# An encoder block in split fp32r products: the norm's weights ride in the first x tile, ScalarE issues the second, and a tile's products run pass by pass

## The diff under test

Three things are changed. The norm's weights `ng` (128 x 8) are put ahead of the first x tile in one array, and one DMA brings both; their own DMA and semaphore are gone. ScalarE issues the DMA of the second x tile, right behind the first; SyncE did before. In `tile_group` and in OUT's first half a tile's 24 products (12 for a piece in OUT) run in three passes over the channels: high x high for all, then low x high, then high x low of the weights; before, the three products of a channel stood together. TensorE now waits for the high part of a weight piece at the start of a tile and for its low part only ahead of the third pass. In the first tiles of A and YA and in the last channel of the first three YB tiles, the first pass waits for the high part of the data, and the later ones for the low part. The two small products of the LayerNorm keep nearly their old places in the order.

```diff
-        ng = take(KT)
+        ng_x = take(KT + KT * KV)
+        x_at = at[0] - KT * KV
+        ng, xt = ng_x[:, 0:KT], ng_x[:, KT:].rearrange("p (k t) -> p k t", k=KT)
...
-                sp.dma_start(xt[:, k, :], xt_d[k]).then_inc(x_in[k], 16)
+                sp.dma_start(xt[:, k, :], xt_d[k - 1]).then_inc(x_in[k], 16)
...
-            sp.dma_start(ng, ng_d).then_inc(ng_in, 16)
-            load_x(1)
...
-            act.dma_start(xt[:, 0, :], xt_d[0]).then_inc(x_in[0], 16)
+            act.dma_start(ng_x[:, 0:KT + KV], x0_d).then_inc(x_in[0], 16)
+            act.dma_start(xt[:, 1, :], xt_d[0]).then_inc(x_in[1], 16)
...
-            act.wait_ge(ng_in, 16)
...
-            dve.wait_ge(ng_in, 16)
+            dve.wait_ge(x_in[0], 16)
...
                 if 0 in ks:
                     claim(what)
-                for k in ks:
-                    if ready is not None:
-                        pe.wait_ge(*ready(k))
-                    if (what[1], k) in asides:
-                        asides[what[1], k]()
-                    for xpart, wpart in PASSES:
+                    pe.wait_ge(w_hi, p + 1)
+                for n, (xpart, wpart) in enumerate(((0, 0), (1, 0), (0, 1))):
+                    if 0 in ks and wpart:
+                        pe.wait_ge(w_lo[p % NS], p // NS + 1)
+                    for k in ks:
+                        if ready is not None:
+                            pe.wait_ge(*ready(k, xpart))
+                        if (what[1], n, k) in asides:
+                            asides[what[1], n, k]()
                         mm = nc.tensor.matmul(out, ws[:, p % NS, wpart, k * P:(k + 1) * P], src[:, k, xpart, cols],
-                                              start=(k == 0 and xpart == 1), stop=(k == KT - 1 and (xpart, wpart) == (0, 0)))
+                                              start=(k == 0 and n == 0), stop=(k == KT - 1 and n == 2))
...
-                    tile_group(p, (name, i), h, CONV_COLS, (lambda k: (h_lo, k + 1)) if (name, i) == ("A", 0) else None)
+                    tile_group(p, (name, i), h, CONV_COLS, (lambda k, part: (h_lo if part else h_hi, k + 1)) if (name, i) == ("A", 0) else None)
...
-                tile_group(PIECE[("YB", m)], ("YB", m), tb, slice(0, OWN), lambda k: (tb_lo, k + 1), range(KT - 1, KT))
+                tile_group(PIECE[("YB", m)], ("YB", m), tb, slice(0, OWN), lambda k, part: (tb_lo if part else tb_hi, k + 1),
+                           range(KT - 1, KT))
             for m in range(3, KT):
-                weights(PIECE[("YB", m)])
                 tile_group(PIECE[("YB", m)], ("YB", m), tb, slice(0, OWN), None, range(KT),
-                           {(3, KT - 2): variances, (5, 1): spread_deviation})
+                           {(3, 2, 2): variances, (5, 0, 4): spread_deviation})
             for m in range(KT):
-                p = PIECE[("YA", m)]
-                weights(p)
-                tile_group(p, ("YA", m), ta, slice(0, OWN), (lambda k: (ta_lo, k // 2 + 1)) if m == 0 else None)
+                tile_group(PIECE[("YA", m)], ("YA", m), ta, slice(0, OWN),
+                           (lambda k, part: (ta_lo if part else ta_hi, k // 2 + 1)) if m == 0 else None)
...
-            for k in range(KT):
-
-                p = PIECE[("OUT", k // 2)]
-                if k % 2 == 0:
-                    weights(p)
-                pe.wait_ge(*bank_free(("YA", k)))
-                for t in range(2):
-                    mm = token_products(bank_of(("OUT", 0, t)), mg, k, t * P, P, p)
+            for q in range(VP):
+                p = PIECE[("OUT", q)]
+                pe.wait_ge(w_hi, p + 1)
+                for xpart, wpart in ((0, 0), (1, 0), (0, 1)):
+                    if wpart:
+                        pe.wait_ge(w_lo[p % NS], p // NS + 1)
+                    for k in (2 * q, 2 * q + 1):
+                        if xpart:
+                            pe.wait_ge(*bank_free(("YA", k)))
+                        else:
+                            pe.wait_ge(mg_hi, k + 1)
+                        for t in range(2):
+                            mm = nc.tensor.matmul(bank_of(("OUT", 0, t))[:], mg[:, k, xpart, t * P:(t + 1) * P],
+                                                  ws[:, p % NS, wpart, k % 2 * CH:(k % 2 + 1) * CH],
+                                                  start=(k == 0 and (xpart, wpart) == (0, 0)), stop=(k == KT - 1 and wpart == 1))
...
```

More of the change, by code:

```diff
@@ L195, with build @@
 PLAN = make_plan()
-def build(nc, xt_d, xo_d, w_d, ng_d, par_d, et_d, mask_d, fg_d, y_d):
+def build(nc, x0_d, xt_d, xo_d, w_d, par_d, et_d, mask_d, fg_d, y_d):
     with ExitStack() as ctx:
@@ L252, in build @@
         fg = take(D)
-        x_at = at[0]
-        xt = take(KT * KV).rearrange("p (k t) -> p k t", k=KT)
+        ng_x = take(KT + KT * KV)
+        x_at = at[0] - KT * KV
+        ng, xt = ng_x[:, 0:KT], ng_x[:, KT:].rearrange("p (k t) -> p k t", k=KT)
         end = at[0]
@@ L311, in build @@
         par_in, mask_in, fg_in = sem("par_in"), sem("mask_in"), sem("fg_in")
-        ng_in, w0_in, w0_hi, w0_lo = sem("ng_in"), sem("w0_in"), sem("w0_hi"), sem("w0_lo")
+        w0_in, w0_hi, w0_lo = sem("w0_in"), sem("w0_hi"), sem("w0_lo")
         et_in, v_in = [sem(f"et_in{b}") for b in range(2)], [sem(f"v_in{b}") for b in range(2)]
@@ L1306, in step @@
                 p = PIECE.get((name, i))
-                if p is not None:
-                    weights(p)
                 if name == "K":
@@ L1328, in branch_b_start @@
             def branch_b_start(m):
-                weights(PIECE[("YB", m)])
-                tile_group(PIECE[("YB", m)], ("YB", m), tb, slice(0, OWN), lambda k: (tb_lo, k + 1), range(KT - 1))
+                tile_group(PIECE[("YB", m)], ("YB", m), tb, slice(0, OWN), lambda k, part: (tb_lo, k + 1), range(KT - 1))
             step("A", 0, 0)
@@ L1369, in _ @@
             for m in range(KT):
-                p = PIECE[("YA", m)]
-                weights(p)
-                tile_group(p, ("YA", m), ta, slice(0, OWN), (lambda k: (ta_lo, k // 2 + 1)) if m == 0 else None)
+                tile_group(PIECE[("YA", m)], ("YA", m), ta, slice(0, OWN),
+                           (lambda k, part: (ta_lo if part else ta_hi, k // 2 + 1)) if m == 0 else None)
             for t in range(2):
                 claim(("OUT", 0, t))
-            for k in range(KT):
-                p = PIECE[("OUT", k // 2)]
-                if k % 2 == 0:
-                    weights(p)
-                pe.wait_ge(*bank_free(("YA", k)))
-                for t in range(2):
-                    mm = token_products(bank_of(("OUT", 0, t)), mg, k, t * P, P, p)
-                    if k == KT - 1:
-                        mm.then_inc(g_done, 1)
-                if k % 2 and k < KT - 1:
+            for q in range(VP):
[13 more added lines that the diff above has]
+                                                  start=(k == 0 and (xpart, wpart) == (0, 0)), stop=(k == KT - 1 and wpart == 1))
+                            if k == KT - 1 and wpart:
+                                mm.then_inc(g_done, 1)
+                if q < VP - 1:
@@ L1442 @@
     from concourse.bass_utils import run_bass_kernel_spmd
-    x = {"p": np.asarray(x_prompt)[0].reshape(-1, GRID, D), "s": np.asarray(x_sample)[0].reshape(-1, GRID, D)}
+    grids = {"p": np.asarray(x_prompt)[0].reshape(-1, GRID, D), "s": np.asarray(x_sample)[0].reshape(-1, GRID, D)}
     pieces = weight_pieces(*(np.asarray(w)[0] for w in (w_in, w_o_b, w_pw_a, w_out)))
@@ L1457 @@
             if r is not None:
-                own[n] = x[which][r]
+                own[n] = grids[which][r]
         own = own.reshape(KV, D)
-        in_maps.append({"xt": np.ascontiguousarray(own.T.reshape(KT, P, KV)), "xo": np.ascontiguousarray(own[OWN0:OWN0 + OWN]), "w": pieces, "ng": ng, "par": par,
+        x = np.ascontiguousarray(own.T.reshape(KT, P, KV))
+        in_maps.append({"x0": np.ascontiguousarray(np.concatenate([ng, x[0]], 1)), "xt": np.ascontiguousarray(x[1:]),
+                        "xo": np.ascontiguousarray(own[OWN0:OWN0 + OWN]), "w": pieces, "par": par,
                         "et": bias_table(np.asarray(rpb)[0], share), "mask": window_mask(share), "fg": fg})
```

## What the kernel has to compute

```python
h = _rmsnorm(x, norm_g)
proj = h @ w_in                       # 1024 x 9216
a_val, a_glu, z_a, q, k, v, z_b, g_logits = jnp.split(proj, ...)
y_a = (_conv_module(a_val, a_glu, dw_w, dw_b, ln_g, ln_b) * jax.nn.silu(z_a)) @ w_pw_a
attn = _neighbourhood_attention(q, k, v, rpb)      # 8 x 16 grid window, relative bias
y_b = (attn * jax.nn.silu(z_b)) @ w_o_b
gates = jax.nn.sigmoid(g_logits + b_gate)
merged = g_a * y_a + g_b * y_b
return x + merged @ w_out             # and a final RMSNorm
```

## Baseline

| what | value |
|---|---|
| time, median of 3 runs | 401.46 us (401.34 to 403.32) |
| profiled execution, its own time | 400.41 us |
| its span, slowest core (core 3) | 398.6 us |
| spans of the 8 cores | 395.7 to 398.6 us |
| PE busy | 382.9 us (96%), 2762 matmuls |
| DVE / ACT / POOL busy | 276.3 (69%) / 229.2 (58%) / 242.6 us (61%) |
| PE in `tile_group` (L1179) | 247.9 us for 1920 matmuls on `h` |
| PE in `token_products` on `h` (L1187) | 21.9 us for 96 matmuls of 512 columns |

### Its profile

One profiled execution on the slowest core, in us unless ns is written; L12 is line 12 of the kernel. 1 busy time (PEld: TensorE's weight loads), 2 busy tenths in 40 slices (PEclk: granted clock), 3 DMA queues, 4 the chain that ended last, 5 costly groups with the idle time before them and its releaser, 6 DMA issues.

```text
span 398.6 us, 7425 instructions; the slowest of 8 cores (395.7 to 398.6 us)
## 1 busy us (share of the span) xinstructions
PE 382.9 (96%) x2762; PEld 365.8 (92%) x2762; DVE 276.3 (69%) x650; ACT 229.2 (58%) x418; POOL 242.6 (61%) x136
## 2 busy tenths in 40 slices
PE   5999999999999999999999999999999899899993
PEld 5788888999999999999999999999999898899882
DVE  0697674787578767957858857858679576755653
ACT  3762565377458457548557547647645754754432
POOL 2248205566867967876776776786756549386301
PEclk9899999999999999999999999999999999999998
DMA  7976426549445436535544535544533335546612
GB/s 195 304 193 225 164 93 184 198 134 287 132 150 168 163 105 195 179 111 166 160 143 138 185 123 164 162 157 146 157 102 111 110 104 159 188 150 197 188 72 105
DMA packets 25283, 63.46 MB, mean 159 GB/s; under 512 B 2720, under 2 KB 9632, under 8 KB 25248
## 3 DMA queue, kind: packets, MB, share of 16 engines
q1 hardware_dynamic: 23504, 59.82, 47.9%
q10 hardware_dynamic: 1744, 3.18, 2.3%
HBM read 59.58 MB, written 3.41 MB: 158 GB/s over the span
## 4 chain that ended last, share of the span: by engine, by line
PE 82%; DVE 7%; ACT 4%; issue 3%; DMA 2%; POOLq 0%; POOL 0%; SPq 0%; DVEq 0%; ACTq 0%
PE pg L1179 57%; PE pg L1187 5%; PE pg L1232 5%; PE pa L1273 3%; PE pO L1296 3%; PE pa L1283 3%; DMA work<-ng 2%; DVE work L1080 2%; PE pa L1232 1%; PE pC L1187 1%; PE pa L1187 1%; ACT ws L568 1%; DVE pt L923 1%; DVE pC L860 1%; DVE work L1072 1%
## 5 line engine op out<-in xcount | busy, mean ns | idle before, releaser
L493 POOL TENSOR_TENSOR ws<-raw,ws 128x1024 fp32r<-128x1024 f32 x82 | 200.2, 2449 | 119.7 <-ACT ws L568 119.6
L1179 PE MATMUL pg<-h,ws 128*128 128x256 f32 (+2 forms) x1920 | 247.9, 288 | 1.4 <-DVE h L1100 1.4
L1179 PEld LDWEIGHTS pg<-h,ws 128*128 128x128 f32 x1920 | 243.0, 190 | 1.9 <-DVE h L1100 1.8
L568 ACT ACTIVATE ws<-raw 128x1024 fp32r<-128x1024 f32 x95 | 99.3, 1051 | 19.6 <-PE pa L1197 7.2
L860 DVE SCALAR_TENSOR_TENSOR pC<-work,pC 128x256 f32<-128x256 f32 x224 | 94.9, 482 | 0.7
L635 ACT ACTIVATE work<-work 128x288 f32<-128x288 f32 x32 | 17.1, 536 | 19.5 <-DVE work L915 19.5
L821 DVE TENSOR_TENSOR ws<-raw,ws 128x1024 fp32r<-128x1024 f32 x13 | 19.6, 1505 | 7.4 <-ACT ws L568 7.3
L1232 PE MATMUL pg<-ws,xg 128*128 128x512 f32 x72 | 21.9, 414 | 2.7 <-ACT xg L578 2.7
L1179 PE MATMUL pg<-xg,ws 128*128 128x256 f32 x168 | 21.5, 285 | 0.9 <-POOL ws L493 0.9
L1187 PE MATMUL pg<-ws,h 128*128 128x512 f32 x96 | 21.9, 389 | 0.0
L1179 PEld LDWEIGHTS pg<-xg,ws 128*128 128x128 f32 x168 | 20.6, 192 | 1.1 <-POOL ws L493 1.1
(11 more groups left out here) (140 smaller groups left out, 418.6 us busy)
## 6 DMA issues: line engine op xcount, KB each, us to landing
raw<-w SPq DMA_DIRECT2D x95, 512.0 KB, 4.2
work<-v_d SPq DMA_DIRECT2D x48, 60.0 KB
v_d<-work ACTq DMA_DIRECT2D x8, 256.0 KB, 2.4
work<-xt SPq DMA_DIRECT2D x7, 288.0 KB, 10.2
work<-et SPq DMA_DIRECT2D x8, 216.0 KB, 3.6
work<-xo SPq DMA_DIRECT2D x1, 1024.0 KB, 8.4
raw<-w SPq DMA_DIRECT2D x2, 256.0 KB, 6.7
work<-fg SPq DMA_DIRECT2D x1, 512.0 KB, 5.5
```

The source lines that it names most:

```text
L493: nc.gpsimd.tensor_tensor(ws[:, p % NS, 1, :], raw[:, p % NS, :], ws[:, p % NS, 0, :].bitcast(F32), ALU.subtract).then_inc(w_lo[p % NS], 1)
L568: nc.scalar.activation(ws[:, p % NS, 0, :], raw[:, p % NS, :], ACT.Copy).then_inc(w_hi, 1)
L1179: mm = nc.tensor.matmul(out, ws[:, p % NS, wpart, k * P:(k + 1) * P], src[:, k, xpart, cols], start=(k == 0 and xpart == 1), stop=(k == KT ...
```

## Forecast, written ahead of the run

TensorE was taken as the bound, busy for 382.9 of 398.6 us. The terms -0.3 + 0.0 + 0.8 + 0.1 = +0.6 us, less some tenths possibly, gave 401.8 us, between 399.7 and 403.2 us.

## Timing with the edit

Slower: a run takes 0.8% more time than it did.

| what | before | after |
|---|---|---|
| time, median of 7 runs each | 401.46 us (400.62 to 403.32) | 404.62 us (404.17 to 405.67) |
| ratio, 95% interval | | 1.008 [1.005, 1.011] |
| profiled execution, its own time | 400.41 us | 404.34 us |
| spans of the 8 cores | 395.7 to 398.6 us | 399.2 to 402.6 us |
| mean granted clock of the cores | 0.991 to 0.998 | 0.982 to 0.994 |

The change made the kernel slower by 0.8%, 3.2 us. In the profiled executions no core got off: even the fastest core of the changed kernel, with 399.2 us, is slower than the slowest of before.

A forecast was written before the change was run, and what follows sets the result against it.

The forecast's parts named there:

- TensorE's pace stays the same, the change can only move waits: Whole kernel: number and shapes of TensorE's products stay, no change of their pace from the new order; only waits move.
- In YB the wait for the low part of the weights goes, and the wait for VectorE grows by as much: 0.0 us: YB's fourth tile: the 0.86 us wait for GpSimd's low part goes, the variance product's 0.68 us wait grows equally: 0.0 us.
- YA's first tile leaves 18 products behind the last wait instead of 12: +0.8 us: YA's first tile: the first pass needs all high parts, ready at 348.48 us; 6 more products remain, 0.13 us each: +0.8 us.
- The +0.1 us for the spread's product: The spread's product, in YB's sixth tile, stands one product later in its tile: +0.1 us.
- The start gains 0.3 us: Start: ScalarE's first x tile split no longer waits 0.43 us for the norm's weights; everything behind moves: -0.3 us.
- the forecast's way to a faster kernel: Start, slowest core: an earlier first tile spares its low clock; some 2 us go, about 399.3 us; faster given 0.18.

## Review

### Why the prediction was wrong: the waits were right, and what the clock does behind them was left out

**What was measured, and its cause.** The kernel went from 401.46 to 404.62 us, ratio 1.008 [1.005, 1.011]; forecast was no change, 401.8 us, within 399.7 to 403.2. The main cause is TensorE's granted clock. The new order makes TensorE idle for 1.8 us in one piece in YB's fourth tile and for 2.1 us in YA's first tile, and behind each the clock falls from 2.4 to 1.2 GHz for a few us: behind the first on 7 of the 8 cores, behind the second on all 8. On the slowest core one drop costs 1.48 us, so two cost 3.0 us of the 4.0 us between the slowest cores' spans (398.6 and 402.6 us). That the clock is the cause is shown by a run in which only filler products were put into the two waits: with 28 products more and the same order it took 401.75 us, ratio 1.0021 to the kernel before instead of 1.008, and the clock stayed at 1.00 in both stages. That is 2.4 us of the 3.2 us by which the kernel had become slower. The rest of the 4.0 us is 0.7 us of order in YA, 0.1 us for the spread's product, which stands one product later, and 0.2 us in small lags ahead of YB and behind OUT's start.

**"TensorE's pace stays the same, the change can only move waits": half right.** From 24 to 320 us the granted clock is 1.00 on all cores before and after; from 100 to 200 us 801 matmuls ran on the slowest core before, and 801 on the slowest after. OUT's 48 products that run pass by pass took 390 ns each in the mean, and 389 ns when the three products of a channel stood together. And with YB's fourth and YA's first tile put back in the old order, with all other tiles still running pass by pass, the kernel took 400.82 us, ratio 1.0005 to before. But the moved waits changed the pace behind them, and that was the loss.

**"In YB the wait for the low part of the weights goes, and the wait for VectorE grows by as much: 0.0 us": the step that failed.** What the wait itself would do was right: it came to 1.79 us, where 0.86 + 0.68 = 1.54 us stood before, and the variance product started at 332.13 us where it had started at 332.08. What TensorE's clock would do behind the longer wait was put at nothing, and it was 1.48 us. Two stretches of 0.86 and 0.68 us with 18 products between them are not the same as one of 1.79 us. The 33 products behind took 4.20 us before; 34 take 5.80 us after. With this tile alone put back to the old order the first drop was gone on all cores, and the time was 401.56 us, ratio 1.0020 to the kernel before. In the five kernels that had the two short stretches in YB none of the 40 cores profiled dropped there.

**"YA's first tile leaves 18 products behind the last wait instead of 12: +0.8 us": right as far as it went, and again without the clock.** From the moment TensorE goes on to OUT's first product 21.73 us passed before and 22.42 us with the fillers: 0.69 us for the order. In the changed kernel it was 23.91 us, 1.48 us more, since its wait of 2.1 us is followed by the second drop. With this tile alone put back the kernel took 402.82 us, ratio 1.0053: its wait was 1.25 us then, and 5 of 8 cores still dropped behind it. The +0.1 us for the spread's product was right too: without a drop it comes 4.62 us behind the variance product instead of 4.50.

**"The start gains 0.3 us": missed in the time; what the start gained was lost to a low pace.** The kernel before with this part alone took 400.93 us, ratio 1.0013 [0.9997, 1.0029]. The wait for the norm's weights did go, 0.43 us of it in the trace of before. On two cores whose weights came at the same time, ScalarE's split of them starting at 7.17 and 7.23 us, TensorE's first product came at 9.05 us before and at 8.64 us with this part alone. But there the low pace held from the first product on, three products in 1.65 us instead of 0.96, and the channel that before began at 14.01 us began at 14.67 us. So the forecast's way to a faster kernel, an earlier first tile that spares a late core its low clock, wasn't taken on this core; that core, with a span of 399.4 us, was the last of its execution. In the changed kernel the slowest core's weights were split at 7.97 us, later still, and its first product came at 9.32 us. The Trainium skill's page "DMA: Bandwidth & Descriptors", under "Issuing engines are not separate DMA queues", says that transfers issued by different engines run on the same 16 DMA engines, so that a second issuing engine saves only issue time. The traces agree: from 6 to 10 us, in stretches of 2 us, the DMA engines' busy share is 0.89 to 1.06 on the cores before, with the second x tile issued by SyncE, and 0.91 to 1.06 after, with ScalarE issuing it.

**What the forecast had in its hands.** It named the low clock at the start, 0.50 from 10.2 to 13.3 us behind an idle stretch of 2.7 us, but as a gain that the change might bring. The same row said what an idle stretch of that order can do to TensorE, and the forecast's own terms said that two such stretches would grow: to 0.86 + 0.68 = 1.5 us in YB, and from 6 products' end at 346.17 us to 348.48 us, 2.3 us, in YA. The strongest way to the slower side was there and was not priced: two drops at a cost read from the start's rows.

The Trainium skill's page "TensorE: Matmul & The Clock Gate", in its section "What's actually happening", says that the throttled clock is the default state and that activity is what releases it; and in "HAM oscillation — how this bites in real kernels" it takes the cost of a drop as the throttled time times one half. The traces agree with the first: keeping TensorE active with fillers kept the clock. By the second, the three stretches of 2 us behind the variance product, with clocks of 0.81, 0.50 and 0.83, give an estimate of (0.19 + 0.50 + 0.17) x 2 us = 1.7 us for a drop; 1.48 us were measured.

**What stays open.** Which cores drop behind a given wait. Behind 2.1 us it was 8 of 8 cores in the changed kernel and 6 of 8 with YB's fourth tile put back; behind 1.8 us 7 of 8 in the changed kernel and 4 of 8 with YA's first tile put back; behind 1.25 us 5 of 8 in that run and 1 of 8 with both tiles put back; behind 1.13 us none, in the kernel before, with the start's part alone and with both tiles and the spread's product put back. Over all kernels longer waits dropped more often, 0 of 24 cores at 1.13 us, 6 of 16 at 1.25, 11 of 16 at 1.8 and 14 of 16 at 2.1 us, but the runs don't show what decides for one core. It is open, too, why one drop in YB lasted long enough to cost 3.0 us. And the second drop's share of the kernel's time isn't shown by itself: with YB's fourth tile put back it was left on 6 of 8 cores, and the kernel still took no longer (ratio 1.0020) than with fillers and no drop (1.0021), though each drop is seen with 1.2 to 1.5 us in the cores' timelines.

### What to carry to other kernels

When TensorE is the bound, count its idle time by stretches and not by the sum: a wait that "is only shifted" into another makes one long stretch out of two short ones, and the clock that falls behind it can cost as much again as the wait. For every wait that a change lengthens to a us or more (here drops followed waits of 1.25 us and longer), price a drop from a stretch of the same trace where one is seen, and compare the granted clock of the stages before and after in short windows, since the page's 40 slices hardly show it. Check the clock row against the time that products of one shape take, as it can miss a slow stretch. A pass over all the high parts first needs the last high part early: in a tile that starts before its data is complete, the order by channel leaves less work behind the last arrival.

### What the runs showed of the hardware

- A wait of 1.8 us in an otherwise dense stream of matmuls was enough for the clock to fall to 1.2 GHz on 7 of 8 cores. A drop cost 1.48 us on most cores, in YB (6.10 against 4.62 us from the variance's to the spread's product) and in YA (23.90 against 22.42 us), 1.2 us at the least and 3.0 us once.
- Two waits of 0.86 and 0.68 us with 18 products between them dropped the clock on none of 40 cores.
- The drop is not certain: at the same wait of 1.78 us and the same program, one core ran 34 products in 5.81 us and another in 4.32 us.
- 28 filler products, 16 of which took 2.08 us, made the changed kernel faster by 0.6% (ratios 1.0021 and 1.008 to the same kernel before).
- The profile's clock row can miss a slow stretch: with the start's part alone it says 1.00 for core 2 from 10.2 to 13.3 us, where three products of 512 columns took 1.49 us, against 0.85 us later on the same core.
